# An eight-core hybrid block: the bias table's spread moved, ring places opened in three parts, one pass put ahead of products and scores, and a weight tile asked later

**Profile.** One profiled execution on the slowest core, in us unless ns is written; L12 is line 12 of the kernel. 1 busy time (PEld: TensorE's weight loads), 2 busy tenths in 40 slices (PEclk: granted clock), 3 DMA queues, 4 the chain that ended last, 5 costly groups with the idle time before them and its releaser, 6 DMA issues.

```text
span 672.9 us, 9789 instructions; the slowest of 8 cores (656.2 to 672.9 us)
## 1 busy us (share of the span) xinstructions
PE 630.9 (94%) x3845; PEld 422.2 (63%) x3845; DVE 367.9 (55%) x776; ACT 243.0 (36%) x422; POOL 23.0 (3%) x40
## 2 busy tenths in 40 slices
PE   6599959999999998989899999999999999999996
PEld 5478846678976775656688555555797784443321
DVE  4679987899989569988646246443131113110000
ACT  4334436557211744566834218433220020020001
POOL 0000013010200000000100000000000000000000
PEclk9699989999999899999989899898999988998889
DMA  8993883511643611100699488998696999999995
GB/s 230 305 311 121 137 222 67 177 64 65 83 92 148 251 62 63 63 28 36 214 307 348 142 319 256 330 350 290 218 279 242 312 345 323 340 335 307 341 328 192
DMA packets 36717, 145.43 MB, mean 216 GB/s; under 512 B 4920, under 2 KB 5512, under 8 KB 32048
## 3 DMA queue, kind: packets, MB, share of 16 engines
q1 hardware_dynamic: 33968, 133.91, 60.1%
q0 software_dynamic: 2704, 10.91, 7.9%
HBM read 142.14 MB, written 3.95 MB: 217 GB/s over the span
## 4 chain that ended last, share of the span: by engine, by line
PE 74%; DMA 12%; DVE 8%; ACT 3%; issue 2%; SPq 1%; DVEq 0%; ACTq 0%
PE bank L720 68%; DMA w_raw<-wstream 4%; DMA w_raw<-own_stream 3%; PE bank L1141 2%; DMA ada_a<-wstream 2%; DMA ada_b<-wstream 2%; PE bank L1151 1%; DVE w_lo L2374 1%; PE bank L1158 1%; DVE score L2243 1%; DVE sgb L2361 1%; DVE small L2242 1%; DMA gate_w<-wstream 1%; PE bank L896 1%; DVE y_lo L2003 1%
## 5 line engine op out<-in xcount | busy, mean ns | idle before, releaser
L720 PE MATMUL bank<-h_hi,w_hi 128*128 128x512 f32 (+1 forms) x176 | 71.2, 405 | 0.0
L720 PE MATMUL bank<-h_hi,w_lo 128*128 128x512 f32 (+1 forms) x176 | 67.7, 385 | 0.0
L720 PE MATMUL bank<-h_lo,w_hi 128*128 128x512 f32 (+1 forms) x176 | 67.7, 384 | 0.0
L720 PE MATMUL bank<-ring_r,own_x 128*64 128x512 f32 x176 | 42.3, 624 | 0.0
L720 PEld LDWEIGHTS bank<-h_hi,w_hi 128*128 128x128 f32 x176 | 33.6, 191 | 13.3 <-issue 7.9
L720 PEld LDWEIGHTS bank<-h_hi,w_lo 128*128 128x128 f32 x176 | 33.6, 191 | 6.1
L720 PE MATMUL bank<-y_hi,w_hi 128*128 128x512 f32 x80 | 34.6, 433 | 2.4 <-DVE y_lo L2003 2.4
L720 PEld LDWEIGHTS bank<-h_lo,w_hi 128*128 128x128 f32 x176 | 33.7, 191 | 5.1
L1978 DVE TENSOR_TENSOR w_lo<-w_raw,w_hi 128x2048 fp32r<-128x2048 f32 (+1 forms) x14 | 29.9, 2135 | 9.4 <-ACT w_hi L1398 8.8
L1398 ACT CAST w_hi<-w_raw 128x2048 fp32r<-128x2048 f32 (+1 forms) x17 | 30.6, 1800 | 10.5 <-DMA w_raw<-wstream 9.6
L720 PE MATMUL bank<-y_lo,w_hi 128*128 128x512 f32 x80 | 33.5, 418 | 0.0
(11 more groups left out here) (467 smaller groups left out, 1321.4 us busy)
## 6 DMA issues: line engine op xcount, KB each, us to landing
ring_r<-own_stream SPq DMA_DIRECT2D x84, 512.0 KB, 13.1
w_raw<-wstream SPq DMA_DIRECT2D x19, 1024.0 KB, 6.1
ring_x<-own_stream SPq DMA_DIRECT2D x24, 512.0 KB, 11.7
ring_h<-own_stream SPq DMA_DIRECT2D x24, 512.0 KB, 17.4
w_raw<-own_stream SPq DMA_DIRECT2D x18, 512.0 KB, 18.4
ada_a<-wstream SPq DMA_DIRECT2D x4, 1024.0 KB, 15.9
ada_b<-wstream SPq DMA_DIRECT2D x4, 1024.0 KB, 16.7
gate_w<-wstream SPq DMA_DIRECT2D x4, 1024.0 KB, 5.8
```

What stands on the lines that cost most here:

```text
L720: return pe.matmul(out, lhsT, rhs, start=start, stop=stop)
```

**Starting point.**

| | before |
|---|---|
| median of 3 runs, us | 669.09 (668.32 to 672.03) |
| the profiled execution, us | 674.72 |
| its span on the slowest core (7), us | 672.9 (cores 656.2 to 672.9) |
| TensorE busy | 630.9 us, 94% |
| VectorE, ScalarE busy | 367.9 us, 243.0 us |
| moved by DMA | 145.43 MB, mean 216 GB/s |
| chain that ended last, by engine | PE 74%, DMA 12%, DVE 8% |

**Task.**

```python
# first block
bias = rel_bias[t5_causal_bucket(jnp.maximum(dist, 0))]
logits = logits + jnp.transpose(bias, (0, 1, 3, 2))
...
# second block: h is the normed output of the first
proj = h @ w_in[l]                       # queries, keys, values and gates of all three mixers
o_ret = retention(rq, rk, rv)            # then groupnorm and silu gate
o_gla = gla(gq, gk, gv, log_a)           # then rmsnorm and silu gate
o_swa = swa_sinks(sq, sk, sv, attn_sinks[l])
projected = jnp.einsum('bsnc,ncd->bsnd', jnp.stack([o_ret, o_gla, o_swa], axis=2), w_branch[l])
merged = jnp.sum(gates * projected, axis=2)
x = x + rmsnorm(merged @ w_out[l], norm_mix_post[l])
h = rmsnorm(x, norm_ffn_pre[l])
x = x + rmsnorm((jax.nn.silu(h @ ffn_w_gate[l]) * (h @ ffn_w_up[l])) @ ffn_w_down[l], norm_ffn_post[l])
```

**Modification.** The bias table is spread after the turned input is asked for, and its landing is waited for ahead of the skewed load. The ten places open in three parts: two after `swa_v`, four after `gla_k` 0, four after `gla_k` 1. The eight places of `ring_h` open eight steps later in the order. `branch2` runs ahead of the first mixed product and the scores. Of the steps, 18 and not 12 are asked ahead of the last split tile.

```diff
-for _slots, _before in ((RING_TILES, "gate0"), (RING_H, "ret_k"), (RING_XT, "gla_v")):
+for _slots, _before in ((2, "gate1"), (4, "gate2"), (4, "gate0"), (RING_H, "branch2"), (RING_XT, "gla_v")):
     _had = RING_OPENS[-1][0]
     RING_OPENS.append((_had + _slots, PASS_END[PASS[_before]] + _had))
...
-            if slot < 2 * RAW_SLOTS:
-                return w_raw[:, slot // 2, 4 * (slot % 2):4 * (slot % 2) + 4, :].rearrange("p k c -> p (k c)")
             if slot < RING_TILES:
-                return ring_w[:, slot - 2 * RAW_SLOTS, :]
+                s = (G["swa_v"][0].s, G["gla_k"][0].s, G["gla_k"][1].s)[(slot + 2) // 4]
+                if slot in (4, 5, 8, 9):
+                    return ring_w[:, s % 2 * 2 + slot % 2, :]
+                return w_raw[:, (s - 1) % RAW_SLOTS, 4 * (slot % 2):4 * (slot % 2) + 4, :].rearrange("p k c -> p (k c)")
...
-            ring_after = {out1 + 2: 5, out1 + 3: 4, out1 + 4: 4, out1 + 5: 1, out1 + 6: 12}
+            ring_after = {out1 + 2: 5, out1 + 3: 4, out1 + 4: 4, out1 + 5: 1, out1 + 6: 18}
...
-                for (_, first), opened in zip(RING_OPENS[1:], [(group_done, done("gla_k", 1)), misc_full("rs1"), misc_full("rx3")]):
+                for (_, first), opened in zip(RING_OPENS[1:], [(group_done, done("swa_v", 0)), (group_done, done("gla_k", 0)),
+                                                               (group_done, done("gla_k", 1)), misc_full("rs1"), misc_full("rx3")]):
...
-            pool.wait_ge(w_high, 4)
-            pool.dma_start(bias_rows.ap(), bass.AP(bias_dram, 0, [[0, P], [1, HEADS * BIAS_LEN]])
-                           ).then_inc(bias_spread, 16)
-            pool.wait_ge(bias_spread, 16)
             pool.wait_ge(u_act, 4)
...
             pool.dma_start(ut[:, :, :].rearrange("p g k -> p (g k)"), u_dram.ap()).then_inc(ut_loaded, 16)
+            pool.dma_start(bias_rows.ap(), bass.AP(bias_dram, 0, [[0, P], [1, HEADS * BIAS_LEN]])
+                           ).then_inc(bias_spread, 16)
...
             pool.wait_ge(y_psum, 4)
+            pool.wait_ge(bias_spread, 16)
             pool.dma_start(bias[:, :, :], bass.AP(
...
+            own_pass("branch2", lambda k: swaT[:, k // 2, by_half(k % 2)])
             mixed("gx", 0, decg)
             pe.wait_ge(*scalar_made("qk3"))
             pe.wait_ge(*vector_made("qk3"))
             ret_scores(0)
             ret_scores(1)
-            own_pass("branch2", lambda k: swaT[:, k // 2, by_half(k % 2)])
             for e in range(1, 4):
```

**Effect.** Change in run time: -1.2%.

| | before | changed |
|---|---|---|
| median of the timed runs, us | 669.09 (668.32 to 672.03) | 661.36 |
| ratio to before, 95% interval | | 0.9875 (0.9854 to 0.9897) |
| the profiled execution, us | 674.72 | 660.46 |
| spans of the cores, us | 656.2 to 672.9 | 649.6 to 658.7 |
| TensorE busy, slowest core | 630.9 us | 612.8 us |

The kernel is 1.25% faster, 7.7 us by the medians. Two of the changed kernel's five timed runs, 673.01 and 675.36 us, fell into a slower state at a lower granted clock, and the ratio leaves them out.

A forecast was written before the change was run, and what follows sets the result against it. The prediction took the end to be set by the weight stream's last 70 loads, after an early stretch held by a late weight tile. It summed 669.1 - 6 (early) - 4 (two late gains of 2) = 659 us, range 650 to 666 us.

The forecast's parts named there:

- The early term, 6 us: Stretch to 103.8 us: without the bias spread beside it, a 1 MB weight tile lands well before 91 us; about 6 us back.
- The idle time of the stream is mostly given back: Late, 400 to 520 us: the change fills some 12 us of idle stream time, but most of it is given back.
- 2 us around 400 to 470 us: First late gain: 2 us kept from filled idle time, before TensorE's full-clock stretch of 470 to 530 us.
- 2 us at 530 to 556 us: Second late gain: 2 us counted at 530 to 556 us, up to the last mixed product near 556 us.
- step 107: Last step the 32 places hold by the last mixed product near 556 us; claimed reached before that in either kernel.
- The way to the other side, 675 us: Places behind scores open 7 us later, key projection tiles some 6 us; no early gain, near 675 us; chance slower 0.06.
- The end follows the opening of the last places: From the last mixed product near 556 us, 70 loads set the end; the chain's longest late piece is 19.99 us DMA.

**Why the prediction held, and where a step of it failed.**

The forecast was 659 us, in a range of 650 to 666; the measured time is 661.36 us, 0.9875 of before. Two things make up most of the gain, about half of it each: the spread of the bias table, a bulk copy of 2.5 MB, no longer holds back a weight tile (the spread moved alone: ratio 0.9948), and the pass put ahead of the scores lets the weight stream catch up before its last places open (that pass moved alone: ratio 0.9951). The stream is the 178 loads of at most 512 KB that bring the weights of a core's own 64 positions. The product of the two ratios is 0.990, and the changed kernel's interval, 0.9854 to 0.9897, lies just below it; with both widths of some 0.002 the difference isn't settled.

*The early term, 6 us.* It was argued that a 1 MB weight tile asked at the same moment as the spread took 27.2 us in place of some 6, with ScalarE and TensorE waiting behind it. This mechanism held. With the spread moved alone, the three 1 MB tiles asked from 60 to 100 us land in 4.7 to 5.9 us by the cores' medians; with the spread left at its old place and all else changed, on the same chip, they take 14.8 to 18.7 us, and in a second trace of the kernel before 12.7 to 19.0 us. In that second trace a wait of 21.6 to 27.7 us for such a tile stands in the chain of seven of the eight cores (not of core 3); with the spread moved it stands in none. The wait of GpSimd for the spread, which the move also takes away, isn't the cause: in the first trace of the kernel before, its next transfer, at 97.89 us on core 7, waited for ScalarE.

The size was nearly twice too high. The first load of the stream, 230 us further on, comes 3.8 us earlier on the mean of the cores of one chip (325.8 us with the spread moved alone, 329.6 with all but that), and by the timed runs the spread alone is worth 3.1 us (662.65 against 665.75 us on that chip). What is left of the stretch isn't the transposes alone, as was said, but VectorE: in the changed kernel's slowest core the chain there is an unbroken row of its work that ends at 99.36 us, and on core 7 it is busy 13.78 of the 15 us from 90 to 105 us.

The Trainium skill, in "DMA: Bandwidth & Descriptors", section "Queues, rings and completion order", states that each DMA engine serves the queues that have work for it in turn, a packet at a time. The trace fits that: tiles on SyncE's queue kept landing while the spread ran on GpSimd's, but three times slower (17.7 us by the median on core 7, against 6.0 us on the same core with the spread elsewhere). That the turns and not the memory, which all eight cores ask at the same time, set that price is not shown.

*The idle time of the stream is mostly given back.* This held, and the runs show how. With the changed kernel's pass put back behind the scores, the places of the ring that open in three parts fill the idle time at 470 to 480 us on core 0 (DMA share 1.00, against 0.57 with the old openings), and the share falls to 0.07 at 490 to 500 us (0.78): the stream only comes sooner to its wait for the scores. That kernel's ratio, 0.9945, is that of the spread alone, so the openings and the later weight tile add nothing that can be measured without the pass. With the pass ahead, taking the openings away gave 0.9910 (0.9879 to 0.9941), whose interval overlaps that of the changed kernel.

*2 us around 400 to 470 us.* This term was wrong. The prediction gave no more of a reason than that TensorE was at full clock, and so not waiting, from 470 to 530 us; the windows before that, in the trace it was made from, have clocks down to 0.82. In the second trace of the same kernel the clock is 1.00, the full 2.4 GHz, there, and from the first load of the stream to the last mixed product it takes 211.7 or 211.8 us on every core, as in every variant run. TensorE alone sets that stretch, whatever the ring does. The low clock was a mark of one execution.

*2 us at 530 to 556 us, and the step that by the last mixed product the stream has made all the loads that its places allow (step 107) before the change as after it.* This step failed. It was argued from the DMA share of 1.00 up to the opening of the last four places that the stream had got as far as the places allow. A full share only says that transfers are under way; how far behind the stream is shows in how long they take to land. With the spread moved alone, the last steps asked for before the opening took 18.3 us on core 0, which is past the opening, and the four loads into the new places then took 10.2 us on the mean of the cores. In the changed kernel those four loads take 6.7 us. On four of its cores the share of the last 10 us has fallen to 0.83 to 0.85, as the stream has run dry; on the other four it is still 1.01 or 1.02, so there the stream is only just in time. All four kernels with the pass ahead have 6.4 to 6.7 us, and from the opening to the store of the result they need 113.0 to 114.1 us. Those without it have 9.7 to 10.4 us and need 116.0 to 116.5 us, but for the first trace of the kernel before, with 8.6 and 114.6 us: its middle was slower, which may have given the stream time to catch up in part, but no run tests that.

So this second late term had about its size, 2 to 3 us, by a cause that the prediction had ruled out: it let the stream reach step 107 in either kernel. That the 4 us of both late terms came near what the pass alone gives, 3.3 us by the timed runs, is luck; and so is in part the sum of 10 us against the measured 7.7, as the early term was too large.

Why the pass helps where the openings do not: it uses eight steps before the wait for the scores, so eight more loads may be asked for in front of that wait (92 in place of 84). At the 340 GB/s of a full window of the changed kernel that is an estimated 12 us of transfers (512 KB each, 1.5 us), while the wait itself comes 7.2 us later after the stream's first load (180.3 against 173.1 us, with and without the pass, on the mean of the cores).

*The way to the other side, 675 us.* It was feared that the eight places behind the scores would open 7 us later and that the moved spread would delay tiles of the key projection. Both came, and neither cost what was feared: the places open 7.2 us later, but eight more loads go ahead of them; and the two tiles beside the moved spread take 19.3 us on core 7, but TensorE is busy 44.53 of the 45 us from 105 to 150 us on every core.

*The end follows the opening of the last places.* This held: 70 loads remain from there, and the time from there to the store stays within 113 to 116.5 us on average though the opening moves between 537.6 and 548.2 us. TensorE waits for the stream at the end, 18.64 and 19.06 us in the changed kernel's chain, 16.89 and 20.13 us in the second trace of the kernel before. The Trainium skill's "HBM Reference", section "Specifications (TRN2)", gives about 358 GB/s as the share of a core when both cores of a pair load. The traces agree over long stretches, which stay below that: from 550 to 630 us, with a DMA share of 1.01, the changed kernel's slowest core moved 327 GB/s, much as the kernel before did on core 0 of its second trace (328). Single windows of 10 us on core 0 went above it, up to 379 GB/s in the changed kernel from 530 to 540 us, while core 1 moved 233.

**What to carry to other kernels.**

A bulk copy that nobody needs yet should not be asked beside a load that the next product waits for; ask it where the trace shows the loads landing far ahead of their use. When a stream is bound by places in a buffer, ask which event opens the last places, and look at how long the loads into them take to land: a full DMA share up to that moment doesn't tell a stream that is just in time from one that is behind. Idle time filled ahead of an earlier wait only moves into that wait, while work that frees places in front of the wait gets the stream through. And look at a second trace before a low clock or a long stretch of one execution becomes a term of a sum.

**What the runs showed of the hardware.**

The stretch from the first load of the stream to the last mixed product took 211.66 to 211.79 us on all 56 cores of seven traces, with the stream beside it: TensorE's own work is repeated that exactly when loads are early enough and the clock stays at 1.00, as it does there. The same spread of 2.5 MB took 20.6 us on one core and 27.8 us on another in the second trace of the kernel before, where all eight cores ask for it within 4.7 us; the cores' first loads of the stream then lay 12.5 us apart, that of the core with the slow spread 11.4 us behind that of the other. Three more traces with the spread at that place have them 13.6, 12.3 and 7.4 us apart; with it moved they lie 5.1 to 7.3 us apart.
